# The last projection's tiles 2 to 7 as three Strassen pairs, with the mixes made on GpSimd

### What does this kernel compute?

```python
D_MODEL, SEQ, DEC_BATCH, DEC_SEQ, PAST_LEN = 1024, 512, 8, 16, 256
MLA_HEADS, QK_NOPE_DIM, QK_ROPE_DIM, V_HEAD_DIM, KV_LORA_RANK = 8, 128, 64, 128, 256

def mla_layer(x, q_pos, c_kv, k_pe, k_pos, norm_w, w_in, q_norm_w, w_uq, w_out, kv_w_uk, kv_w_uv):
    B, T, _ = x.shape
    u = rmsnorm(x, norm_w) @ w_in
    cq = rmsnorm(u[..., :Q_LORA_RANK], q_norm_w)
    gate = u[..., Q_LORA_RANK:]
    q = (cq @ w_uq).reshape(B, T, MLA_HEADS, QK_NOPE_DIM + QK_ROPE_DIM)
    q_nope = q[..., :QK_NOPE_DIM]
    q_pe = rope(q[..., QK_NOPE_DIM:], q_pos)
    q_lat = jnp.einsum('bthn,rhn->bthr', q_nope, kv_w_uk)
    o_lat = mla_attend(q_lat, q_pe, q_pos, c_kv, k_pe, k_pos)
    o = jnp.einsum('bthr,rhv->bthv', o_lat, kv_w_uv).reshape(B, T, MLA_GATE_WIDTH)
    return x + (o * jax.nn.silu(gate)) @ w_out      # the last projection: (512 x 1024) @ (1024 x 1024) for the prompt

y = rmsnorm(x, final_norm_w)
```

### Which lines change?

The 2 x 2 blocks of the product for one pair of output tiles are: two weight tiles (w0, w1), the upper and lower half of the 1024 features (`KH` = 4 blocks of 128 each), and the left and right half of the prompt (`QUARTER` = 256 tokens). Three pairs (tiles 2 and 3, 4 and 5, 6 and 7) are computed by Strassen's method in its form with 7 products and shared sums. A product is 4 calls of 256 columns. GpSimd makes four mixes of the tokens once (128 x 1024 elements each) and four mixes of the weights for each pair (128 x 512 elements each). ScalarE copies the first product out of PSUM. VectorE adds the products to the tiles of `x1` in six steps. Tiles 0 and 1 stay as they were. A turn of the loop over the streams now has 5 + 5 calls of 256 columns where it had 3 + 3 calls of 512 (the first turn has 3 + 1 of 512 and 2 of 256; behind the loop there are 8 and 14 calls of 256). GpSimd waits for the last pair's projections, copies the keys of streams 0 to 2, makes the mixes of the first pair and of the tokens, and makes the mixes of the other pairs at the head of its turns 3 and 6.

```diff
+        lsq_flat, cq_flat, raw_rot = (t.rearrange("p a b -> p (a b)") for t in (lsq, cq, arena[:, pe_at:pe_at + 2 * T].rearrange("p (a b) -> p a b", a=2)))
+        QUARTER = SEQ // 2
+        last_x_mix = [shaped(part[:, 0:KH * QUARTER], (KH, QUARTER)) for part in (lsq_flat, cq_flat, raw_rot, arena[:, root_at:root_at + 2 * T])]
+        last_w_mix = gate_w_mix[0:2] + [shaped(part[:, KH * QUARTER:KH * QUARTER + KH * P], (KH, P)) for part in (lsq_flat, cq_flat)]
+        last_p1, last_u2, last_u4 = rstd[:, 0:QUARTER], rstd[:, QUARTER:2 * QUARTER], gate_u4[:, 0:QUARTER]
...
-        out_after = {0: (0, 1), 1: (2,), 3: (3,), 4: (4,), 5: (5,)}
+        LAST_MM, LAST_TOOK = 7, 6
+        N_STRASSEN = KD // 2 - 1
+        L_FIRST, L_SECOND, L_OTHER, L_THIRD, L_FOURTH, L_FIFTH, L_SEVENTH = range(7)
+        squares_after = {0: (0, 1), 2: (2,), 3: (3,), 5: (4,), 6: (5,)}
+        kept_before_turn, kept_after_turn = {1: 1}, {3: 2, 6: 3}
+        took_after = {1: ((1, L_SECOND), (1, L_OTHER)), 2: ((1, L_THIRD), (1, L_FOURTH)), 3: ((1, L_FIFTH), (1, L_SEVENTH)),
+                      4: ((2, L_SECOND), (2, L_OTHER)), 5: ((2, L_THIRD), (2, L_FOURTH), (2, L_FIFTH)), 6: ((2, L_SEVENTH),)}
+        last_took_early, last_took_late = ((3, L_SECOND), (3, L_OTHER)), ((3, L_THIRD), (3, L_FOURTH), (3, L_FIFTH), (3, L_SEVENTH))
...
+        def last_part(m, which):
+
+            at = ((LAST_MM * (m - 1) + which) % 2) * SEQ
+            return work[1][:, at:at + QUARTER]
...
             out_order = iter([(t, k) for t in range(2) for k in range(KD - 2)]
-                             + [(t, k) for t in range(2) for k in (KD - 2, KD - 1)]
-                             + [(t, k) for t in range(2, KD) for k in range(KD)])
+                             + [(t, k) for t in range(2) for k in (KD - 2, KD - 1)])
 
             def out_calls(n):
 
@@ -1314,16 +1345,10 @@
                     t, k = next(out_order)
                     w = t % 2
                     if k == 0:
-                        if t < SLOTS:
-                            slot = (2 + t) % SLOTS
-                            pe.wait_ge(w_in[slot], c.next(w_in[slot], step=16))
-                        else:
-                            pe.wait_ge(out_w_in, 16 * (KD - SLOTS))
-                        if (due := c.all(O.free[w])) is not None:
-                            pe.wait_ge(O.free[w], due)
-                        else:
-                            pe.wait_ge(E.free[1], c.all(E.free[1]))
-                            pe.wait_ge(gate_out, GATE_OUT * (PAIRS - 1))
+                        slot = 2 + t
+                        pe.wait_ge(w_in[slot], c.next(w_in[slot], step=16))
+                        pe.wait_ge(E.free[1], c.all(E.free[1]))
+                        pe.wait_ge(gate_out, GATE_OUT * (PAIRS - 1))
...
+            def last_products():
+
+                upper, lower, left, right = slice(0, KH), slice(KH, KD), slice(0, QUARTER), slice(QUARTER, SEQ)
+
+                def product(m, which, weights, tokens_of, fresh=True):
+                    for k in range(KH):
+                        last = mm(last_part(m, which), weights[:, k, :], tokens_of[:, k, :], start=fresh and k == 0,
+                                  stop=k == KH - 1, skip_group_check=True)
+                        if k == KH - 1:
+                            last.then_inc(last_mm, 1)
+                        yield
+
+                def took(m, which):
+                    pe.wait_ge(last_took, last_read(m, which))
+
+                for m in range(1, N_STRASSEN + 1):
+                    if m == 1:
+                        w0, w1 = ring[:, 0], ring[:, 1]
+                        for slot in range(2):
+                            pe.wait_ge(w_in[slot], c.next(w_in[slot], step=16))
+                        pe.wait_ge(O.free[0], c.all(O.free[0]))
+                    else:
+                        w0, w1 = out_w[:, 2 * m - 4], out_w[:, 2 * m - 3]
+                        pe.wait_ge(out_w_in, 16 * (KD - SLOTS))
+                        took(m - 1, L_FIFTH)
+                    yield from product(m, L_FIRST, w0[:, upper], og[:, upper, left])
+                    if m == 1:
+                        pe.wait_ge(O.free[1], c.all(O.free[1]))
+                        pe.wait_ge(last_mixed, LAST_MIXED + TOKENS_MIXED + 4)
+                    else:
+                        took(m - 1, L_SEVENTH)
+                    pe.wait_ge(last_mixed, LAST_MIXED + W_MIXED[m - 1] + 2)
+                    yield from product(m, L_SECOND, last_w_mix[1], last_x_mix[1])
+                    pe.wait_ge(last_kept, LAST_KEPT + m)
+                    yield from product(m, L_OTHER, w0[:, lower], og[:, lower, left], False)
+                    took(m, L_SECOND)
+                    yield from product(m, L_THIRD, last_w_mix[0], last_x_mix[0])
+                    pe.wait_ge(last_mixed, LAST_MIXED + W_MIXED[m - 1] + 4)
+                    took(m, L_OTHER)
+                    yield from product(m, L_FOURTH, last_w_mix[3], og[:, lower, right])
+                    took(m, L_THIRD)
+                    yield from product(m, L_FIFTH, last_w_mix[2], last_x_mix[2])
+                    took(m, L_FOURTH)
+                    yield from product(m, L_SEVENTH, w1[:, lower], last_x_mix[3])
+
+            last_calls = last_products()
+
+            def fill(n):
+
+                for _ in range(n):
+                    next(last_calls)
...
             for b in range(STREAMS - 1):
                 sample_scores(b + 1)
-                out_calls(3)
+                if b:
+                    fill(5)
+                else:
+                    out_calls(3)
                 sample_turn(b)
-                out_calls(3)
+                if b:
+                    fill(5)
+                else:
+                    out_calls(1)
+                    fill(2)
                 sample_outputs(b)
             sample_turn(STREAMS - 1)
-            out_calls(4)
+            fill(8)
             sample_outputs(STREAMS - 1)
-            out_calls(6)
+            fill(14)
...
+                        pe.wait_ge(last_took, last_read(N_STRASSEN, L_SEVENTH))
...
+            def keep_first(m):
+                act.wait_ge(last_mm, last_done(m, L_FIRST))
+                if m > 1:
+                    act.wait_ge(last_took, last_read(m - 1, L_SECOND))
+                nc.scalar.activation(last_p1, last_part(m, L_FIRST), ACT.Copy).then_inc(last_kept, 1)
+
             def square_out(t):
-                act.wait_ge(O.free[t % 2], c.next(O.free[t % 2]))
+                if t < 2:
+                    act.wait_ge(O.free[t % 2], c.next(O.free[t % 2]))
+                else:
+                    act.wait_ge(last_tiles, LAST_TILES + t - 1)
...
+                if b in kept_before_turn:
+                    keep_first(kept_before_turn[b])
                 sample_turned(b)
-                for t in out_after.get(b, ()):
+                if b in kept_after_turn:
+                    keep_first(kept_after_turn[b])
+                for t in squares_after.get(b, ()):
                     square_out(t)
...
+            def took_last(m, which):
+
+                left, right = slice(0, QUARTER), slice(QUARTER, SEQ)
+                even, odd = x1[:, 2 * m, 0:SEQ], x1[:, 2 * m + 1, 0:SEQ]
+                part = last_part(m, which)
+                dve.wait_ge(last_mm, last_done(m, which))
+                if which == L_SECOND:
+                    dve.wait_ge(last_kept, LAST_KEPT + m)
+                    v.tensor_tensor(last_u2, part, last_p1, ALU.add).then_inc(last_took, 1)
+                    dve.wait_ge(last_took, last_read(m, which))
+                    v.tensor_tensor(odd[:, left], odd[:, left], last_u2, ALU.add).then_inc(dve_own, c.up(dve_own))
+                    return
+                if which == L_OTHER:
+                    v.tensor_tensor(even[:, left], even[:, left], part, ALU.add).then_inc(last_took, 1)
+                    return
+                if which == L_THIRD:
+                    v.tensor_tensor(last_u4, part, last_u2, ALU.add).then_inc(last_took, 1)
+                    dve.wait_ge(last_took, last_read(m, which))
+                    both = x1[:, 2 * m:2 * m + 2, right]
+                    v.tensor_tensor(both, both, last_u4.unsqueeze(1).to_broadcast([P, 2, QUARTER]), ALU.add).then_inc(dve_own, c.up(dve_own))
+                    return
+                dve.wait_ge(dve_own, c.all(dve_own))
+                if which == L_FOURTH:
+                    v.tensor_tensor(even[:, right], even[:, right], part, ALU.add).then_inc(last_took, 1)
+                    dve.wait_ge(last_took, last_read(m, which))
+                    v.tensor_copy(tile_done, eps_t[:]).then_inc(last_tiles, 1)
...
+                if which == L_FIFTH:
+                    op = v.tensor_tensor(two(odd), two(odd), part.unsqueeze(1).to_broadcast([P, 2, QUARTER]), ALU.add)
+                    op.then_inc(last_took, 1)
+                    dve.wait_ge(last_took, last_read(m, which))
```

(75 more changed lines are left out.)

### What did one profiled run look like?

One profiled execution on the slowest core, in us unless ns is written; L12 is line 12 of the kernel. 1 busy time (PEld: TensorE's weight loads), 2 busy tenths in 40 slices (PEclk: granted clock), 3 DMA queues, 4 the chain that ended last, 5 costly groups with the idle time before them and its releaser, 6 DMA issues.

```text
span 1008.1 us, 11587 instructions
## 1 busy us (share of the span) xinstructions
PE 986.0 (98%) x4180; PEld 617.9 (61%) x4180; DVE 541.1 (54%) x1087; ACT 411.4 (41%) x804; POOL 431.2 (43%) x404
## 2 busy tenths in 40 slices
PE   7999999999899999999999999999999999999998
PEld 5766776767554453535446777777666666656655
DVE  6875472745667786879755323253254435443225
ACT  3576877766664736345321000011222324242221
POOL 1675885867426848586420454111530312200110
PEclk9999999999989999999999999999999999999999
DMA  7225225252486999999798122212211111303202
GB/s 276 89 65 205 74 91 180 89 182 88 143 305 265 375 413 365 400 348 386 304 344 300 42 84 84 83 43 108 96 44 43 45 43 45 123 17 116 83 27 104
DMA packets 45576, 164.22 MB, mean 163 GB/s; under 512 B 4996, under 2 KB 8200, under 8 KB 36560
## 3 DMA queue, kind: packets, MB, share of 16 engines
q1 hardware_dynamic: 45520, 163.49, 43.8%
HBM read 106.25 MB, written 57.23 MB: 162 GB/s over the span
## 4 chain that ended last, share of the span: by engine, by line
PE 67%; DVE 2%; POOL 1%; ACT 1%; issue 1%; DMA 0%; SPq 0%; ACTq 0%; POOLq 0%; DVEq 0%
PE work_a L766 7%; PE work_a L1120 6%; PE work_b L1329 5%; PE work_b L766 5%; PE bank L1204 5%; PE work_b L1413 5%; PE work_a L1096 4%; PE bank L1087 3%; PE work_b L1072 3%; PE work_a L1013 3%; PE work_b L1204 3%; PE bank L1374 2%; PE work_a L1399 2%; PE work_a L1359 1%; PE bank L1526 1%; PE work_a L1204 1%
## 5 line engine op out<-in xcount | busy, mean ns | idle before, releaser
L2713 POOL TENSOR_TENSOR arena<-arena 128x640 f32<-128x640 f32 x96 | 138.7, 1464 | 39.5 <-ACT arena L1567 37.0
L2323 DVE SCALAR_TENSOR_TENSOR arena<-arena,bank 128x512 f32<-128x512 f32 x128 | 87.0, 742 | 38.2 <-PE bank L1087 38.2
L2887 POOL COPY arena<-arena 32x640 f32<-32x640 f32 x20 | 16.9, 844 | 123.1 <-ACT arena L1873 116.8
L888 PE MATMUL work_a<-arena 128*128 128x320 f32 x224 | 65.0, 433 | 0.2 <-DVE arena L2058 0.2
L888 PE MATMUL work_a<-arena,ring 128*128 128x320 f32 x224 | 64.9, 432 | 0.0
L1120 PE MATMUL work_a<-arena 128*128 128x512 f32 x128 | 64.1, 613 | 0.0
L888 PE MATMUL work_b<-arena 128*128 128x320 f32 x224 | 62.7, 432 | 0.0
L766 PE MATMUL work_a<-arena,ring 128*128 128x320 f32 x192 | 54.2, 442 | 6.3 <-DMA ring<-in_stream 6.3
L888 PEld LDWEIGHTS work_a<-arena 128*128 128x128 f32 x224 | 42.5, 190 | 18.2 <-DVE arena L2058 0.7
L888 PEld LDWEIGHTS work_b<-arena 128*128 128x128 f32 x224 | 42.6, 190 | 17.7
L888 PEld LDWEIGHTS work_a<-arena,ring 128*128 128x128 f32 x224 | 42.3, 190 | 17.3
(11 more groups left out here) (361 smaller groups left out, 2033.7 us busy)
## 6 DMA issues: line engine op xcount, KB each, us to landing
ring<-in_stream SPq DMA_DIRECT2D x66, 512.0 KB, 3.6
arena<-in_c SPq DMA_DIRECT2D x32, 1024.0 KB, 8.2
out_s_c<-arena SPq DMA_DIRECT2D x32, 1024.0 KB, 6.2
arena<-in_keys SPq DMA_DIRECT2D x8, 664.0 KB, 4.0
z_scratch<-arena SPq DMA_DIRECT2D x16, 320.0 KB, 3.0
v_scratch<-arena SPq DMA_DIRECT2D x20, 256.0 KB, 2.3
k_scratch<-arena SPq DMA_DIRECT2D x4, 1280.0 KB, 5.4
arena<-k_scratch SPq DMA_DIRECT2D x4, 1280.0 KB, 9.0
```

Source lines behind the costliest of these rows:

```text
L888: last = mm(quarter[q], weights[:, k, :], tokens_of[:, k, :], start=fresh and k == 0, stop=k == KH - 1, skip_group_check=True)
L2323: op = v.scalar_tensor_tensor(ct[s % CS][:, g, :], ct[s % CS][:, g, :], decb[:, h, b:b + 1], bank[g][:, :], ALU.mult, ALU.add)
L2713: op = g.tensor_tensor(dst, dst, parts[(adds[0] - adds[1]) % len(parts)], ALU.add)
```

### How long did it take before?

| | us |
|---|---|
| time, median of 3 runs | 1010.26 |
| time of the profiled execution | 1009.91 |
| its span in the profile | 1008.1 |
| PE (TensorE) busy | 986.0 (98%) |
| DVE (VectorE) busy | 541.1 (54%) |
| POOL (GpSimd) busy | 431.2 (43%) |
| ACT (ScalarE) busy | 411.4 (41%) |
| mean granted TensorE clock | 0.994 of full speed |

### What was predicted before the run?

TensorE was taken to bound 890 to 1003 us: 41.3 us of calls removed and 36.3 us added give 4.9 us less, with 0.5 to 1 us allowed for stumbles. Forecast 1006.1 us, a gain of 4.2 us, range 1004.8 to 1008.9.

### Faster or slower?

Change in run time: +0.19%.

The changed kernel is slightly slower: 1012.38 us (median of 22 runs, 1009.61 to 1015.27) against 1011.03 us for the kernel before (median of 22, 1008.1 to 1013.08). The ratio is 1.0019, with a 95% interval of 1.0011 to 1.0028. The forecast was 1006.1 us and a gain. The profiled execution took 1013.12 us, with a span of 1011.3 us and a mean granted clock of 0.991.

A forecast was written before the change was run, and what follows sets the result against it.

The forecast's parts named there:

- what bounds the stretch and what the change removes: From 890 to 1003 us TensorE bounds; 41.3 us of 512-column calls removed, 36.3 us of 256-column calls added, 4.9 us less.
- the time of the mixes, and that they end in time: Three late token mixes after 916.53 us: about 2.33 us each, ending near 923.6 us; TensorE wants them at about 925.3 us.
- This point, named as the tightest: Late token mixes on GpSimd, wanted after stream 2's scores and two more calls: ready with 1.7 us left.
- The step that failed: Loop over the streams: VectorE done with a stream's probabilities 2.0 us after its scores; stumbles cost 0.5 to 1 us.
- the allowance: Stumbles at the tight but short hand-overs: 0.5 to 1 us in all.
- The hand-over that was named as tight: Turn 3: VectorE adds the fifth product (0.7 us) after the probabilities; the next pair wants that bank 2.9 us after the scores.
- The named other way: VectorE's traffic slows GpSimd: token mixes 3.9 us, 2.9 us late, turns 1 to 6 lose 4.2 us; 1012.5 us; slower: 0.05.

### Why was the prediction wrong?

**The main cause.** Once the last head's outputs are ready, GpSimd makes three subtractions of 128 x 1024 elements of them, the late token mixes (2.35 us each, one behind the other, from 917.1 to 924.1 us). They met VectorE's scaling of the attention probabilities of streams 0 and 1, two short instructions for each stream. The pair for stream 0 took 4.13 us in place of 0.49, the pair for stream 1 took 1.11. TensorE waited for the first pair ahead of its transposes. Ahead of the first Strassen product it waited for VectorE's add of output tile 0, which stood behind the second pair in VectorE's queue. The two waits made 3.76 us idle. TensorE's granted clock fell to 0.50, the 1.2 GHz level, until about 931 us, and that cost another 3.19 us. Together 6.95 us, more than the 4.9 us that the change takes from TensorE. With 2 of 256 columns of the late mixes left, the kernel took 0.9967 of the time before; with the mixes alone added to the kernel before, 1.0071; with the mixes kept but begun after both scalings, 0.9973.

**Right: what bounds the stretch and what the change removes.** The prediction took TensorE as the bound and a call of 256 columns at half of one of 512, 4.9 us less work in all. Ten pieces of 256 columns took 2.16 us, and a later turn of the loop took 7.36 us in place of 8.20. With the late mixes nearly left out, the loop was 4.2 us shorter than before, with one wait of 0.6 us in it (below). So the 4.9 us stand.

**Right: the time of the mixes, and that they end in time.** The prediction put them at 2.33 us each and their end near 923.6 us; they took 2.35 us and ended at 924.1 us, before TensorE could use them. This point, named as the tightest, cost nothing. It was the wrong question: it asked when GpSimd's results would be ready, not what its instructions would do to others while they ran.

**The step that failed.** The prediction took VectorE's durations from the trace before, where GpSimd did nothing between 883 and 922 us, and allowed 0.5 to 1 us for all late hand-overs in the loop. The change put 7 us of GpSimd work exactly on VectorE's most urgent chain, and the allowance should have been 7.6 us: the loop took 68.92 us where 66.25 less 4.9 was planned. The hand-over that was named as tight, VectorE's add of the fifth product before the next pair wants its half of PSUM in turn 3, cost at most 0.07 us.

The trace before had the sign of it. Three times, first at 736 us, GpSimd's weight mixes for the gate run beside VectorE's adds and copies, and at 881 us the same copies run with no mix beside them:

```profile
736.94 1.81 DVE L2475 TENSOR_TENSOR xc<-xc,arena 128x640 f32<-128x640 f32 x1
738.78 2.43 DVE L2517 COPY arena<-xc 64x128 f32<-64x128 f32 x2
...
881.50 0.50 DVE L2517 COPY arena<-xc 64x128 f32<-64x128 f32 x2
...
736.13 1.94 POOL L2924 TENSOR_TENSOR arena<-ring 128x512 f32<-128x512 f32 x1
```

Two copies of 64 x 128 elements took 2.43 us beside the mixes and 0.50 us alone; the add L2475 took 1.81 us and 0.85 us alone. The prediction read only GpSimd's side of this stretch.

**The named other way had the direction reversed.** It had GpSimd slowed by VectorE in proportion to its work, token mixes of 3.9 us in place of 2.33, and 1012.5 us in all. The time came close to that (1012.4) by luck: the mixes ran at full speed, and it was VectorE that stood still. The 1.94 us that it scaled up fit one wait and not a slower rate. That weight mix began at 736.13 us, 0.05 us behind an add of VectorE that ended at 736.91, and took 0.7 us more than the 1.3 us of the two last mixes of the same set.

**How VectorE is held up.** Each scaling instruction waited for the end of the GpSimd instruction that was running. The one of 16 columns took 1.71 us and ended at 919.50 us, where the first mix ended at 919.47; the one of 256 columns took 2.50 us and ended at 921.92, where the second mix ended at 921.77. With each mix cut in two, GpSimd was busy for 7.5 us in place of 7.0, and the pair for stream 0 took 1.97 us instead of 4.13. The Trainium skill's page "SBUF — State Buffer", section "SBUF: two separate sides", calls this an exclusive lock on a port pair that VectorE and GpSimd share, held for a whole instruction, and names the two-port modes and operations with two inputs in SBUF (the memory of the operands) as VectorE's side of it. These runs agree for the scaling, an SBUF to SBUF operation with one tensor input. That the scaling ran in such a mode no run shows directly. The kernel with the late mixes nearly left out shows an add with two SBUF inputs beside a GpSimd sum of squares:

```profile
926.64 1.27 POOL L3114 TENSOR_TENSOR xc<-xc 128x512 f32<-128x512 f32 x1
...
926.81 0.42 DVE L2694 TENSOR_TENSOR rstd<-work_b,rstd 128x256 f32<-128x256 f32 x1 [0.96 <-PE work_b L1366]
927.27 0.92 DVE L2696 TENSOR_TENSOR arena<-arena,rstd 128x256 f32<-128x256 f32 x1
```

The trace agrees for these too: L2696, with both inputs in SBUF, took 0.92 us and ended 0.28 us behind the GpSimd instruction; with none beside it, it takes 0.42. L2694, with one input in PSUM (`work_b`, where TensorE puts its results), took its 0.42 us beside the same instruction, and a reduce out of PSUM took 0.43 us beside a running mix. Operations on a single column, SBUF to SBUF, took their 0.15 and 0.16 us beside the third token mix. So in these traces it depends on an instruction's inputs and shape whether it is held up: those with an input in PSUM and those of one column were not.

**Idle time cost more than its length.** The prediction counted a wait of TensorE at its length. The clock fell to 0.50 though no single idle piece was longer than 2.0 us; there were two of 1.8 and 2.0 us, 1.2 us apart. With useless matmuls in both, VectorE was as late as before, the granted clock stayed at 1.00, and the ratio fell from 1.0019 to 0.9993. The Trainium skill's page "TensorE: Matmul & The Clock Gate", section "What's actually happening", gives the same two levels and says that activity decides between them; the trace shows both, 1.00 and 0.50.

**A smaller term of the same kind.** In turn 6 GpSimd's sums and differences of weight blocks for the third Strassen pair met the scaling of stream 7: a scaling instruction took up to 1.43 us where 0.35 is the most before, and TensorE waited some 0.6 us. It is in every kernel with the Strassen pairs. It wasn't isolated by a run of its own. It is most of the gap between the 4.9 us of the plan and the 4.2 us of the loop with the late mixes nearly left out.

### What carries over to other kernels?

Before work is put on GpSimd beside VectorE, list VectorE's SBUF to SBUF instructions in that stretch (of more than one column), and who waits for them. Look in the trace for the same kind of instruction beside GpSimd elsewhere. Count for each such instruction up to one whole GpSimd instruction of delay (here 2.35 us behind an operation of 0.35), and put the GpSimd work after the urgent ones: begun 3.2 us later, the same mixes turned a loss of 0.2% into a gain of 0.3%. Price a wait of TensorE at its length plus what the clock takes behind it, here 3.2 us on 3.8 us, and look at the granted clock of the stretch, not at its mean over the span (0.991 against 0.994).

### What did the runs show of the hardware that was not expected?

- A small VectorE instruction can take as long as the GpSimd instruction that it meets. The scaling of 128 x 256 elements took 2.50 us and that of 128 x 16 took 1.71 us beside mixes of 2.35 us; alone they take 0.35 and 0.23 us.
- VectorE does not wait for GpSimd's whole queue. With three mixes queued back to back its two instructions ended at the first and at the second boundary, and the mixes still began 2.3 us apart, at their own pace.
- The clock fell after idle pieces of 1.8 and 2.0 us close together, and after one of 2.84 us in the kernel with the mixes in halves. It did not fall after a single one of 1.54 us.
